# Glu, both projections and the last output projection by seven half-block products instead of eight, with the weight sums made by the vector engines in f32

### What is the reference?

```python
# second_block, l = 512 tokens
y_a = (attn * jax.nn.silu(a_gate)) @ w_attn_proj                    # [512, 1024] @ [1024, 2048]
y_ssm = jax.nn.gelu(y_ssm.reshape(b, l, SSM_W)).astype(x.dtype)
glu_a, glu_b = jnp.split(y_ssm @ w_glu + b_glu, 2, axis=-1)         # [512, 1024] @ [1024, 2048]
y_s = (glu_a * jax.nn.sigmoid(glu_b) * jax.nn.silu(z)) @ w_ssm_proj # [512, 1024] @ [1024, 2048]
merged = jax.nn.sigmoid(g_a) * y_a + jax.nn.sigmoid(g_s) * y_s
x = x + merged @ w_out                                              # [512, 2048] @ [2048, 2048]
```

### What does the change do?

Glu and both projections are split into 24 groups. A group makes two 128-channel tiles of output for all tokens from a 2x2 split of the weights (four blocks of four 128x128 tiles) and a 2x2 split of the activations (halves of the channels, halves of 256 tokens). It forms seven products of four f32 matmuls with 256 columns (Winograd's form of Strassen's product). The sums of activation blocks are made once per stage; the sums of weight blocks are made per group by GpSimd (`combine`), two groups ahead. Three PSUM banks take the products in turn; ScalarE copies the first product out, VectorE adds the other six into SBUF, seven additions per group. The output projection is done in four panels of 512 columns, each with 14 products of eight matmuls with 256 columns into six banks; VectorE makes its four weight sums per panel. `mix` now has one bank where it had two, the softmax of VectorE is split in two parts, and the last rows of x are loaded by panel.

```diff
 U_IN, GATE_A, GATE_S, Z_GATE, ATT = range(0, 16), range(16, 32), range(32, 48), range(48, 56), range(56, 76)
-GLU, S_OUT, A_OUT, W_OUT = range(76, 92), range(92, 108), range(108, 124), range(124, 156)
+GLU, S_OUT, A_OUT = range(76, 92), range(92, 108), range(108, 124)
 SPILLED = 56
 EIGHT = range(76, 124)
+GROUPS = 24
 Q_AT, GLU_AT, U_AT, Z_AT, GA_AT, GS_AT = 0, 0, 2560, 3584, 4608, 6656
-STARTS = [0, 1, 8, 12] + list(range(16, 76, 2)) + list(range(76, 156, 4))
+STARTS = [0, 1, 8, 12] + list(range(16, 76, 2)) + list(range(76, 124, 4))
 PANELS = len(STARTS)
+GLU_PANEL = STARTS.index(GLU[0])
+OUT_PANELS = 4
+OUT_ORDER = [4 * q + i for q in range(4) for i in (0, 2, 1, 3)]
...
+        if panel >= GLU_PANEL + 2:
+            sp.wait_ge(seven.made, 14 * (panel - 1 - GLU_PANEL))
+        elif panel >= 2:
             sp.wait_ge(self.product, last_unit(panel - 2) + 1)
...
+    def combine(self, pool, n):
+
+        b11, b12, b21, b22 = self.blocks(n)
+        t1, t2, t4 = (self.sums[:, n % 2, i, :, :] for i in range(3))
+        self.arrived(pool, n)
+        if n >= 2:
+            pool.wait_ge(self.made, 7 * n - 8)
+        pool.tensor_tensor(t1, b12, b11, ALU.subtract).then_inc(self.summed, 1)
+        pool.wait_ge(self.summed, 4 * n + 1)
+        pool.tensor_tensor(t2, b22, t1, ALU.subtract).then_inc(self.summed, 1)
+        pool.tensor_tensor(b12, b22, b12, ALU.subtract).then_inc(self.summed, 1)
+        pool.wait_ge(self.summed, 4 * n + 2)
+        pool.tensor_tensor(t4, b21, t2, ALU.subtract).then_inc(self.summed, 1)
+
+    def read(self, eng, n, i):
+
+        if i == 0:
+            eng.wait_ge(self.first_kept, n + 1)
+        else:
+            eng.wait_ge(self.taken, 7 * n + (1, 2, 3, 5, 6, 7)[i - 1])
+
+    def product(self, pe, n, i, weights, left):
+
+        m = 7 * n + i
+        if m >= 3:
+            self.read(pe, (m - 3) // 7, (m - 3) % 7)
+        elif m < 2:
+            self.dense.freed(pe, GLU[0] - 2 + m)
+        for k in range(4):
+            mm = pe.matmul(self.place[m % 3], weights[:, k, :], left[:, k, :], start=(k == 0), stop=(k == 3))
+        mm.then_inc(self.made, 1)
...
+    def keep_one(self, act, n):
+
+        bank = self.made_in(act, n, 0)
+        if n >= 2:
+            act.wait_ge(self.taken, 7 * n - 12)
+        act.activation(self.kept[:, n % 2, 0, :], bank, ACT.Copy).then_inc(self.first_kept, 1)
+
+    def add(self, dve, n, i, to, other, bias=None):
+
+        bank = self.made_in(dve, n, i)
+        if bias is None:
+            ins = dve.tensor_tensor(to, bank, other, ALU.add)
+        else:
+            ins = dve.scalar_tensor_tensor(out=to, in0=bank, scalar=bias, in1=other, op0=ALU.add, op1=ALU.add)
+        ins.then_inc(self.taken, 1)
...
+                    if i < 8:
+                        seven.one(pe, i, y11)
+                        pe.wait_ge(y_sums, 2)
+                        seven.six(pe, i, ys2)
+                        seven.two(pe, i, y12)
+                        pe.wait_ge(y_third, 1)
+                        seven.seven(pe, i, ys3)
+                        turn(i)
+                        seven.five(pe, i, ys1)
+                        seven.four(pe, i, y22)
+                        pe.wait_ge(y_sums, 3)
+                        seven.three(pe, i, ys4)
+                    else:
+                        pe.wait_ge(glu_ready, 4)
+                        seven.one(pe, i, g11)
+                        pe.wait_ge(glu_sums, 10)
+                        seven.six(pe, i, gs2)
+                        seven.two(pe, i, g12)
+                        pe.wait_ge(glu_sums, 12)
+                        seven.seven(pe, i, gs3)
+                        turn(i)
+                        seven.five(pe, i, gs1)
+                        seven.four(pe, i, g22)
+                        seven.three(pe, i, gs4)
                     mix(i)
-                pe.wait_ge(put, 16)
-                for u in A_OUT:
-                    dense.unit(pe, u, att_T)
-                pe.wait_ge(merged, 16)
-                for u in W_OUT:
-                    dense.unit(pe, u, part_T)
+                for n in range(16, GROUPS):
+                    pe.wait_ge(put, 8)
+                    seven.one(pe, n, q11)
+                    pe.wait_ge(att_sums, 6)
+                    seven.six(pe, n, qs2)
+                    pe.wait_ge(put, 16)
+                    seven.two(pe, n, q12)
+                    pe.wait_ge(att_sums, 8)
+                    seven.seven(pe, n, qs3)
+                    seven.five(pe, n, qs1)
+                    seven.four(pe, n, q22)
+                    seven.three(pe, n, qs4)
+
+                def out_product(q, left, j, right):
+                    if q >= 6:
+                        out_read(pe, q - 6)
+                    for k in range(8):
+                        mm = pe.matmul(out_place[q % 6], left[:, k, j * P:(j + 1) * P], right[:, k, :], start=(k == 0), stop=(k == 7))
+                    mm.then_inc(out_made, 1)
+
+                for w in range(OUT_PANELS):
+                    b11, b21, b12, b22 = blocks_of(wide_slot[w % 2], 8)
+                    t1, t2, t4 = out_sums
+                    pe.wait_ge(merged, 8)
+                    for h in range(2):
+                        pe.wait_ge(out_in[w % 2][h], 16 * (w // 2) + 16)
+                    for j in range(2):
+                        out_product(14 * w + j, m11, j, b11)
+                    for j in range(2):
+                        q = 14 * w + 2 + 6 * j
+                        pe.wait_ge(out_combined, 4 * w + 2)
+                        pe.wait_ge(out_sums_made, 30)
+                        out_product(q, ms2, j, t2)
+                        pe.wait_ge(merged, 16)
+                        out_product(q + 1, m12, j, b21)
+                        pe.wait_ge(out_combined, 4 * w + 4)
+                        pe.wait_ge(out_sums_made, 32)
+                        out_product(q + 2, ms3, j, b12)
+                        out_product(q + 3, ms1, j, t1)
+                        out_product(q + 4, m22, j, t4)
+                        out_product(q + 5, ms4, j, b22)
...
+                dve.wait_ge(dense.product, GLU[0])
+                dve.tensor_tensor(ys1, y21, y22, ALU.add).then_inc(y_sums, 1)
+                dve.wait_ge(y_sums, 1)
+                dve.tensor_tensor(ys2, ys1, y11, ALU.subtract).then_inc(y_sums, 1)
+                dve.wait_ge(y_sums, 2)
+                dve.tensor_tensor(ys4, y12, ys2, ALU.subtract).then_inc(y_sums, 1)
...
+                def combine_out(w, which):
+                    slot = wide_slot[w % 2]
+                    b11, b21, b12, b22 = blocks_of(slot, 8)
+                    t1, t2, t4 = out_sums
+                    if which == 0:
+                        for h in range(2):
+                            dve.wait_ge(out_in[w % 2][h], 16 * (w // 2) + 16)
+                        if w:
+                            dve.wait_ge(out_made, 14 * w - 2)
+                        else:
+                            dve.wait_ge(seven.made, 7 * GROUPS)
+                        dve.tensor_tensor(t1, b12, b11, ALU.subtract).then_inc(out_combined, 1)
+                    elif which == 1:
+                        dve.wait_ge(out_combined, 4 * w + 1)
+                        dve.tensor_tensor(t2, b22, t1, ALU.subtract).then_inc(out_combined, 1)
+                    elif which == 2:
+                        dve.wait_ge(out_combined, 4 * w + 2)
+                        if w:
+                            dve.wait_ge(out_made, 14 * w - 1)
+                        dve.tensor_tensor(t4, b21, t2, ALU.subtract).then_inc(out_combined, 1)
+                    else:
+                        dve.tensor_tensor(b12, b22, b12, ALU.subtract).then_inc(out_combined, 1)
...
                 for i in range(16):
                     if i:
                         gate(i - 1)
                     if i < 15:
-                        soften(i + 1)
+                        soften_a(i + 1)
+                    seven.u2(dve, i)
+                    take_corner(i)
+                    if i < 15:
+                        soften_b(i + 1)
+                    seven.u3(dve, i)
+                    if i == 13:
+                        sum_att(0, 0)
+                    evict(i)
                 gate(15)
-                for j, u in enumerate(A_OUT):
-                    bank = dense.done(dve, u)
-                    n = 24 + j
-                    dve.wait_ge(returned[n % 4], 16 * (n // 4) + 16)
-                    dve.tensor_tensor(back[:, n % 4, :], bank[:, :], back[:, n % 4, :], ALU.mult).then_inc(dense.bank_free[u % 2], 1)
-                    dense.freed(dve, u)
-                    dve.wait_ge(parted, j + 1)
-                    dve.tensor_tensor(part_T[:, j, :], part_T[:, j, :], back[:, n % 4, :], ALU.add).then_inc(merged, 1)
-                dve.wait_ge(rows_loaded, 16)
-                for m, u in enumerate(W_OUT):
-                    bank = dense.done(dve, u)
```

(183 more changed lines are left out.)

218 lines of the change are left out of this document (177 added, 41 removed).

### Where does the old version spend its time?

How to read it: one execution, slowest core, us unless ns; L and a number is a source line. 1 busy time by engine, 2 the same in 40 slices (tenths; PEclk the granted TensorE clock), 3 DMA queues, 4 the chain that set the end, 5 groups by cost and what they waited for, 6 DMA issues and landing times.

```text
span 4053.8 us, 44731 instructions
## 1 busy us (share of the span) xinstructions
PE 3686.1 (91%) x19229; PEld 1910.6 (47%) x19229; DVE 1019.7 (25%) x1931; ACT 534.7 (13%) x947; POOL 236.0 (6%) x238
## 2 busy tenths in 40 slices
PE   4999999999799887777777759999999999999999
PEld 2455555555445432322322248554444444554588
DVE  2234555456511200000000035146000121221100
ACT  1122221222201100000000031100110111321000
POOL 0000000000000000000000000020200000121000
PEclk9999999999899899999999989999999999999999
DMA  3212111220231799999999973225342312223231
GB/s 91 62 51 56 44 44 44 55 54 27 100 138 42 287 421 422 422 422 421 421 419 420 411 193 122 93 70 134 93 112 85 99 62 83 78 72 140 94 104 63
DMA packets 326125, 666.09 MB, mean 164 GB/s; under 512 B 42748, under 2 KB 245926, under 8 KB 272069
## 3 DMA queue, kind: packets, MB, share of 16 engines
q1 hardware_dynamic: 317621, 632.16, 43.1%
q0 software_dynamic: 8336, 31.47, 2.1%
HBM read 636.44 MB, written 43.91 MB: 168 GB/s over the span
## 4 chain that ended last, share of the span: by engine, by line
PE 42%; SPq 21%; DMA 1%; issue 1%; ACT 0%; DVE 0%; POOL 0%; POOLq 0%; DVEq 0%; ACTq 0%
SPq L1728 21%; PE stream_bank L2197 20%; PE stream_bank L2195 8%; PE stream_bank L2188 8%; PE experts_run_bank L1774 1%; PE stream_bank L2474 1%; DMA whole_big<-in_expert_w_down 1%; PE stream_bank L2531 1%; PE stream_bank L2555 1%; PE experts_run_bank L1794 0%; PE stream_bank L2542 0%; PE stream_bank L2089 0%; DMA results<-whole_big,one_put 0%; DMA whole_big<-results 0%; PE stream_bank L2520 0%
## 5 line engine op out<-in xcount | busy, mean ns | idle before, releaser
L2197 PE MATMUL stream_bank<-whole_big 128*128 128x512 f32 x1920 | 830.2, 593 | 0.0
L362 PE MATMUL first_bank<-whole_big 128*128 128x512 f32 x1344 | 637.4, 612 | 9.0 <-DMA whole_big<-in_w_in 9.0
L1774 PE MATMUL experts_run_bank<-whole_big 128*64 128x512 f32 x2048 | 490.1, 626 | 170.9 <-DMA whole_big<-in_expert_w_gate 101.8
L2197 PEld LDWEIGHTS stream_bank<-whole_big 128*128 128x128 f32 x1920 | 363.2, 190 | 450.7 <-issue 450.2
L1774 PEld LDWEIGHTS experts_run_bank<-whole_big 128*64 128x64 f32 x2048 | 170.2, 143 | 490.1 <-issue 489.9
L362 PEld LDWEIGHTS first_bank<-whole_big 128*128 128x128 f32 x1344 | 241.7, 191 | 271.9 <-issue 251.9
L2195 PE MATMUL stream_bank<-whole_big 128*128 128x256 f32 x1536 | 341.8, 386 | 13.8 <-ACT whole_big L2635 10.9
L2188 PE MATMUL stream_bank<-whole_big 128*128 128x512 f32 x768 | 336.8, 594 | 0.9 <-DVE whole_big L2945 0.5
L2195 PEld LDWEIGHTS stream_bank<-whole_big 128*128 128x128 f32 x1536 | 297.2, 194 | 57.1 <-issue 13.0
L1794 PE MATMUL experts_run_bank<-whole_big 128*64 128x512 f32 x1024 | 230.0, 596 | 35.0 <-DMA whole_big<-in_expert_w_down 22.6
L2188 PEld LDWEIGHTS stream_bank<-whole_big 128*128 128x128 f32 x768 | 143.3, 190 | 171.1 <-issue 168.1
(11 more groups left out here) (417 smaller groups left out, 2726.8 us busy)
## 6 DMA issues: line engine op xcount, KB each, us to landing
whole_big<-in_expert_w_gate SPq DMA_DIRECT2D x128, 1024.0 KB, 27.9
whole_big<-in_expert_w_up SPq DMA_DIRECT2D x128, 1024.0 KB, 29.6
whole_big<-in_expert_w_down SPq DMA_DIRECT2D x128, 1024.0 KB, 26.8
whole_big<-in_w_in SPq DMA_DIRECT2D x110, 1024.0 KB, 7.7
whole_big<-in_w_out SPq DMA_DIRECT2D x32, 1024.0 KB, 7.4
gates_two<-whole_big SPq DMA_DIRECT2D x40, 256.0 KB, 8.1
whole_big<-gates_two POOLq DMA_DIRECT2D x40, 256.0 KB, 3.0
whole_big<-in_x SPq DMA_DIRECT2D x2, 4096.0 KB, 15.3
```

The source lines that it names most:

```text
L362: mm = pe.matmul(bank[:, :], slot[:, k, sub * P:(sub + 1) * P], u_T[:, k, :], start=(k == 0), stop=(k == KD - 1))
L1774: mm = pe.matmul(bank[self.half(h), :], self.x_T[:, PARTS * q + k, self.half(h)], self.ring[slot][:, k, :], start=(q == 0 and k == 0), sto ...
L2197: mm = pe.matmul(bank[:, :], slot[:, k, (u % 2) * P:(u % 2 + 1) * P], left[:, k, :], start=(k == 0), stop=(k == KD - 1))
```

### How long did it take before?

| What | Value |
|---|---|
| median of three runs | 4054.63 us |
| the profiled execution, its own time | 4055.56 us |
| its span | 4053.8 us |
| mean granted TensorE clock | 0.974 of full |
| PE / DVE / ACT / POOL busy share of the span | 91% / 25% / 13% / 6% |
| L2188 matmuls (Glu and both projections, 128x512) | 768, 336.8 us busy |
| L2195 matmuls (128x256, the output projection and the first units) | 1536, 341.8 us busy |

### What happened to the run time?

Faster: a run takes 1.2% less time than it did.

The kernel takes 4005.34 us (median of four runs, 4002.52 to 4010.14) where it took 4054.24 us (four runs, 4052.93 to 4055.05): ratio 0.988, 95% interval 0.9865 to 0.9894, so 49 us or 1.2% faster. The profiled execution took 4005.54 us with a span of 4003.8 us.

A forecast was written before the change was run, and what follows sets the result against it. TensorE's own work alone was taken to set the end: 65 us of columns saved, less about 11 us for product starts and 11 us of waits, leaves 43 us gained, 4012 us, range 3998 to 4034 us.

The forecast's parts named there:

- What bounds it: From the gates to the end TensorE runs without gaps, so only its own work sets the end.
- The columns saved, 65 us: TensorE's matmuls: Glu and projections go from 327 to 290 us, output projection from 221 to 193 us, together 65 us less.
- The cost of starting a product: Each product of 8 or 16 instructions, where a unit had 32, costs some 0.07 us to start; about 11 us lost.
- The vector work off the path: Per group, VectorE's seven additions take 3 us, GpSimd's sums and gating 8 to 10 us (nearly full), two groups ahead.
- the feared loss: GpSimd and VectorE slow each other; 24 groups wait some 3 us each, about 4065 us; chance of slower 0.05.
- The waits at stage changes, 11 us: TensorE waits some 6 us before Glu, 2 us Glu to projection, 2 to 3 us before the output projection.

### Why was the prediction right, and where its terms missed?

The kernel is 49 us faster (4054.24 to 4005.34 us) because TensorE, which sets the end, has fewer columns to stream: 768 matmul instructions of 512 columns became 1344 of 256, and 1024 of 256 became 896, at the same rate, 0.215 us per 256 columns at full clock, before and after. That is 65.3 us. Computing one of the seven products twice, so that there are eight again, gave 4078.55 us, slower than the kernel before (4052.96 us beside it): without the eighth product's saving the rest of the change is a loss.

- What bounds it: said to be TensorE alone. Right: 372 instructions in 80 us in the middle of the groups, no wait there, and an eighth product lengthened a step from 16.31 to 18.04 us, just its own 1.72 us.
- The columns saved, 65 us: right, 65.3 us.
- The cost of starting a product, about 0.07 us for each of the shorter ones, 11 us in all: wrong. It had been read from 215.5 ns against half of 426.7, taken as the share of one start in a unit of 32 instructions. No stretch of a trace shows 426.7 ns (188 instructions in 80 us are 425.5 ns each); a unit of Glu or of a projection had 16 instructions and only one of the output projection 32; and the 2 ns were already in the 215.5 ns by which the new instructions had been priced, so they were charged twice. The stretch of products of 8 instructions runs at 0.2151 us per instruction, that of 16 at 0.2154, and units of 32 before at 0.2154. So those 2 ns go with the 256-column instruction, not with the start of a product, and no cost of a start shows. This is the term of the sum that was wrong in kind.
- The vector work off the path: right. VectorE took 0.42 us per addition and GpSimd 1.28 us per weight sum. GpSimd, said to be nearly full, was not: it was busy 8.1 us of a step of 16.31 us (one group and the attention beside it), and 48.9 of 80 us in the middle of the attention projection. With GpSimd's group sums cut to 4 columns the kernel took the same 4005.36 us, and 3.1 us less from the start of Glu to the end, 2.7 of it in waits at stage changes. So the feared loss, the two engines slowing each other until the groups wait, did not come: GpSimd does slow VectorE (whose busy time in 80 us falls from 38.1 to 34.4 us without GpSimd's sums), but TensorE never waited for it inside a stage. That it is the lead of two groups that takes it up was not tested. The time named for that loss, 4065 us, does not follow from its terms either: 24 waits of 3 us on top of 4012 us make 4084 us.
- The waits at stage changes, 11 us: too small. Before Glu 5.8 us (6 said), Glu to projection 2.7 (2 said), before the attention projection 1.1, and before the output projection 10.2 us (2 to 3 said): 19.8 us, where the kernel before had 2.4. The last one had been worked out from VectorE's weight sums, and for these it holds: the second was ready 2.6 us after TensorE had stopped. What TensorE waited for was GpSimd's last activation sums, 256 columns each, which take 0.72 us alone and 2.65 us while VectorE adds two operands from SBUF. With VectorE's four sums of the first output panel cut to 4 columns the wait was 2.4 us, though the DMA engines were fully busy; with the last activation sums given to VectorE, ahead of its weight sums, it was 5.9 us.
- Not in the sum: TensorE's clock. Behind the waits of 5.8 and 10.2 us the granted clock was 0.69 for 7.7 us and 0.83 for 9.2 us, parts of them at 1.2 GHz instead of 2.4, which cost 3.6 us more. The Trainium skill, "TensorE: Matmul & The Clock Gate", Part 1, "The HAM clock gate", has these two states, idle at 1.2 GHz and busy at 2.4 GHz; the trace agrees in both places, with the lower granted clock right behind a wait and 1.00 in the busy stretches between.
- So 43 us was forecast and 45.9 came about from the start of Glu on. Two missed terms, 11 us too much for the starts and some 10 too little for waits and clock, cancelled each other nearly; that the sum came so close is luck. The other 4.1 us of the profile lie ahead of the change: Glu began at 3427.87 in place of 3431.98 us. In six profiles of kernels that do the same work up to there it began anywhere from 3425.3 to 3432.4 us, and the last 956.7 us of that were the same in all six: the differences arise earlier. Those 4.1 us arise behind a wait of TensorE that ended at 2379.6 us in both kernels; from there to the same instruction near 2475 us the kernel before took 95.7 us, with a granted clock of 0.88 from 2380 to 2475 us, and the kernel after 91.6 us, with 0.93. The kernel after with GpSimd's group sums cut took 95.7 us there as well, with 0.87, so the change is not what makes the difference. In the six that wait also ended at different times, 2377.2 to 2381.2 us, whose cause stays open; that the clock sets the 90.3 to 95.7 us behind it is read from the traces and was not tested by a run.

### What carries over to other kernels?

Where TensorE streams without gaps, seven half-block products for eight pay by the columns saved, and here products of 8 instructions cost nothing extra over units of 32; look for the loss at the stage changes, where the first sums of a stage have nothing to hide behind. A short GpSimd instruction that the next stage waits for should not run beside long VectorE instructions with two SBUF operands: put both on one engine, the awaited one first. Price a wait of several microseconds of TensorE with the slower clock behind it.

### What did the runs show of the hardware that was not expected?

- Where both add operands from SBUF, GpSimd's and VectorE's instructions alternate one for one: 0.72 us became 2.65 us, and VectorE's 2.28 us became 2.70, at the same time. The two engines side by side took 13.9 us for the twelve sums ahead of the output projection, VectorE alone 12.8 us.
- Products of 4, 8 and 16 f32 matmuls of 256 columns, each with its own wait on a semaphore ahead of it that had already been met, all ran at 0.2151 to 0.2154 us per instruction.
- After a wait of 5.8 us, 25 instructions took 7.63 us in place of 5.4, at a granted clock of 0.69 (0.50 at first, then 1.00).
